# Multiplying gate rows into output weights instead of into results, in a two-block decoder kernel

## What was changed

The gate row is now multiplied into the weights, not into the product: since the gate is one value per output column, (h @ W) * gate = h @ (W * gate). For mixer 2, mixer 3 and the last down product, VectorE multiplies each landed piece of 128 x 1024 in place in `ring` before ScalarE takes its high part; a new semaphore `w_gated` counts the pieces. Eight multiplies stand in the head loop of mixer 2 (one per turn, after the head's scaling), eight in mixer 3's attention (after `nsa_finish` of groups 4 to 11), and 22 in the last down product (two pieces ahead). At those three hand-overs `part_added` adds a bank straight from PSUM to `x_tok`. Feed-forward 1 keeps the old hand-over. ScalarE and the output store now wait on the banks' release instead of `x_ready_v`, and the third gate row's load waits for the eight multiplies of mixer 2.

```diff
--- before.py
+++ after.py
...
@@ -706,14 +706,17 @@
         STAGE_KEYS = [tok_keys("mix1"), down_keys(0), tok_keys("mix2"), down_keys(1), tok_keys("mix3"), down_keys(2)]
         STAGE_Y = [y1, yf, y2, yf, y3, yf]
         HALF_FIRST = (0, 2, 4)
+        FOLDED = (2, 4, 5)
         PARTS, X_DONE, STAGE_DONE = [], {}, []
         for stage in range(6):
             order = [(half, t) for half in range(2) for t in range(NT)]
             PARTS.append(order if stage in HALF_FIRST else sorted(order, key=lambda part: part[1]))
             done = STAGE_DONE[-1] if STAGE_DONE else 0
-            for n, (half, t) in enumerate(PARTS[-1]):
-                X_DONE[stage, t, half] = done + (n + 1 if stage >= 2 else t + 1)
-            STAGE_DONE.append(done + (2 * NT if stage >= 2 else NT))
+            if stage not in FOLDED:
+                for n, (half, t) in enumerate(PARTS[-1]):
+                    X_DONE[stage, t, half] = done + (n + 1 if stage >= 2 else t + 1)
+                done += 2 * NT if stage >= 2 else NT
+            STAGE_DONE.append(done)
 
         def part_key(stage, half, t):
 
@@ -726,6 +729,10 @@
 
 
         RET_HALVINGS = HD.bit_length() - 1
+
+        GATED = [("mix2", 0, u, q) for u in range(2) for q in range(4)] + [("mix3", 2, u, q) for u in range(2) for q in range(4)] \
+            + [("down", 3, 2, k) for k in range(FT)]
+        GATED_AT = {(name, i, k): n + 1 for n, (name, _, i, k) in enumerate(GATED)}
 
         LAST_ORDER = [(2, 0), (2, 1), (3, 0), (3, 1), (2, 2), (3, 2), (2, 3), (3, 3)]
         OUT_STEPS = [("x", 0), ("x", 1), ("w", 0), ("x", 2), ("x", 3), ("w", 1), ("x", 4), ("x", 5), ("x", 6), ("x", 7)] \
@@ -789,7 +796,10 @@
 
             def load_gate(m):
 
-                pool.wait_ge(s["x_ready_v"], STAGE_DONE[m])
+                if m in FOLDED:
+                    pool.wait_ge(s["w_gated"], 8)
+                else:
+                    pool.wait_ge(s["x_ready_v"], STAGE_DONE[m])
                 pool.dma_start(row[:, m % 2, :], io["ada_b_2"][m, 2 * D:3 * D].partition_broadcast(P)).then_inc(s[f"gate_row_in{m % 2}"], 16)
 
             for i, (name, t) in enumerate([(name, t) for name in ROPED if name != "kk" for t in range(NT)]):
@@ -876,7 +886,10 @@
 
             def x_part_ready(stage, t, half):
 
-                act.wait_ge(s["x_ready_v"], X_DONE[stage, t, half])
+                if stage in FOLDED:
+                    evacuated(act, part_key(stage, half, t))
+                else:
+                    act.wait_ge(s["x_ready_v"], X_DONE[stage, t, half])
 
             def sqrt_table():
 
@@ -995,6 +1008,11 @@
                     a.activation(q_stage[:, kt], p, ACT.Identity, scale=q_gain[:, kt:kt + 1], bias=q_shift[:, kt:kt + 1])\
                         .then_inc(free(("xT", i, kt)), 1)
 
+            def weight_gated(name, i, k):
+
+                if (name, i, k) in GATED_AT:
+                    act.wait_ge(s["w_gated"], GATED_AT[name, i, k])
+
             def high(key, src, to=w_hi):
 
                 if key in highs:
@@ -1020,6 +1038,7 @@
             def out_weight(name, i):
 
                 w = arrived(act, (name, i // 4), ((i % 4) // 2,))
+                weight_gated(name, i // 4, i % 4)
                 high(((name, i // 4), i % 4), w[:, (i % 4) * PIECE:(i % 4 + 1) * PIECE])
 
             def up_out(i, u):
@@ -1064,11 +1083,13 @@
                         if u and q == 2:
                             up_silu(i, u - 1)
                 w = arrived(act, ("down", i, 0), (0,))
+                weight_gated("down", i, 0)
                 high(("down", i, 0), in_halves(w, 2, PIECE)[:, 0, 0])
                 for k in range(2):
                     hid_ready(act, i, 2 * FFN_UNITS - 3)
                     a.activation(hid_parts(k)[0], hid[:, k], ACT.Copy).then_inc(s["hid_hi"], 1)
                 up_first(i, FFN_UNITS - 1)
+                weight_gated("down", i, 1)
                 high(("down", i, 1), in_halves(w, 2, PIECE)[:, 0, 1])
                 up_silu(i, FFN_UNITS - 1)
                 if i < 2:
@@ -1078,6 +1099,7 @@
                     for k in range(k0, k0 + n):
                         if k == k0 + n // 2:
                             arrived(act, ("down", i, g), (1,))
+                        weight_gated("down", i, k)
                         high(("down", i, k), in_halves(w, n // 2, PIECE)[:, (k - k0) // (n // 2), (k - k0) % (n // 2)])
                         if k < 2:
                             continue
@@ -1356,7 +1378,8 @@
             norm(5)
             ffn(2)
             for t in range(NT):
-                x_part_ready(5, t, 1)
+                for half in range(2):
+                    x_part_ready(5, t, half)
                 act.dma_start(out[0, t * P:(t + 1) * P, :], x_tok[:, t]).then_inc(s["out_done"], 16)
             act.wait_ge(s["out_done"], 16 * NT)
 
@@ -1464,6 +1487,29 @@
                 if i != 2:
                     early_lows(i, slice(0, 1))
 
+            def gate_weights(n):
+
+                name, m, i, k = GATED[n]
+                for half in range(2):
+                    evacuated(dve, ("ada", m, 4 + half))
+                gate = row[:, m % 2, :]
+                if name == "down":
+                    g0 = next(g for g, (k0, n) in enumerate(down_groups) if k0 <= k < k0 + n)
+                    k0, n = down_groups[g0]
+                    h, at = (k - k0) // (n // 2), (k - k0) % (n // 2)
+                    w = in_halves(arrived(dve, ("down", i, g0), (h,)), n // 2, PIECE)[:, h, at]
+                else:
+                    w = arrived(dve, (name, i), (k // 2,))[:, k * PIECE:(k + 1) * PIECE].rearrange("p (k n) -> p k n", k=2)
+                    gate = bcast(gate[:, i * HALF:(i + 1) * HALF].unsqueeze(1), [P, 2, HALF])
+                v.tensor_tensor(w, w, gate, ALU.mult).then_inc(s["w_gated"], 1)
+
+            def part_added(stage, half, t):
+
+                key = part_key(stage, half, t)
+                p = filled(dve, key)
+                f = slice(half * HALF, (half + 1) * HALF)
+                v.tensor_tensor(x_tok[:, t, f], x_tok[:, t, f], p, ALU.add).then_inc(free(key), 1)
+
             def gated(stage, m, half, t):
 
                 key = part_key(stage, half, t)
@@ -1485,14 +1531,12 @@
                     early_lows(i, slice(0, 3))
                 if stage in HALF_FIRST:
                     for t in range(NT):
-                        gated(stage, m, 0, t)
-                        if t:
-                            gated_added(stage, 0, t - 1)
-                    gated_added(stage, 0, NT - 1)
+                        part_added(stage, 0, t)
                 for t in range(NT):
-                    if stage in HALF_FIRST:
-                        gated(stage, m, 1, t)
-                        gated_added(stage, 1, t)
+                    if stage in FOLDED:
+                        if stage not in HALF_FIRST:
+                            part_added(stage, 0, t)
+                        part_added(stage, 1, t)
                     else:
                         gated(stage, m, 0, t)
                         gated(stage, m, 1, t)
@@ -1654,6 +1698,9 @@
                     for mj in ada_after.get((i, u), []):
                         ada_sum(*mj)
                 w = arrived(dve, ("down", i, 0), (0,))
+                if i == 2:
+                    gate_weights(16)
+                    gate_weights(17)
                 low(("down", i, 0), in_halves(w, 2, PIECE)[:, 0, 0])
                 for k in range(2):
                     hid_low(i, k)
@@ -1673,6 +1720,8 @@
                         low(("down", i, k), in_halves(w, n // 2, PIECE)[:, (k - k0) // (n // 2), (k - k0) % (n // 2)])
                         if k >= 2:
                             hid_low(i, k)
+                        if i == 2 and k + 2 < FT:
+                            gate_weights(16 + k + 2)
                     for mj in ada_down.get(i, [])[g:g + 1]:
                         ada_sum(*mj)
 
@@ -2000,6 +2049,8 @@
                     after()
                     dve.wait_ge(s["ho_gated"], h + 1)
                     v.tensor_tensor(w, w, bcast(r.unsqueeze(2), [P, NT, P]), ALU.mult).then_inc(free(("ho", h)), 1)
+                if i < HH:
+                    gate_weights(i)
                 if i == HH + 2:
                     out_weight("mix2", 2)
                 if i >= 3:
@@ -2213,6 +2264,8 @@
                 v.tensor_tensor(n_tmp[:, g % 2].rearrange("p (q g d) -> p g q d", q=2, g=4), p.rearrange("p (g q d) -> p g q d", g=4, q=2),
                                 bcast(rden[:, g % 2].rearrange("p (q g) -> p g q", q=2).unsqueeze(3), [P, 4, 2, HD]),
                                 ALU.mult).then_inc(free(("nsa", "B", g)), 1)
+                if 4 <= g < 12:
+                    gate_weights(8 + g - 4)
 
             attention("nsa", lambda i: None, nsa_finish)
             out_parts(2, "mix3")
```

(2 more changed lines are left out.)

## The computation

```python
D_MODEL, SEQ, FFN_HIDDEN = 1024, 512, 2816

def second_block(x, c, ada_w, ada_b, ...):          # x: (1, 512, 1024)
    mods = jnp.einsum('bd,lde->lbe', jax.nn.silu(c), ada_w) + ada_b[:, None, :]
    for layer in range(2):
        shift, scale, gate = jnp.split(mods[2 * layer], 3, axis=-1)
        h = rms_norm_2(x, norm_mix[layer]) * (1 + scale[:, None, :]) + shift[:, None, :]
        y = hgrn2_mixer(h, ...) if layer == 0 else nsa_mixer(h, ...)   # each ends in: o.reshape(1, 512, 1024) @ w_out
        x = x + gate[:, None, :] * y
        shift, scale, gate = jnp.split(mods[2 * layer + 1], 3, axis=-1)
        h = rms_norm_2(x, norm_ffn[layer]) * (1 + scale[:, None, :]) + shift[:, None, :]
        a, b = jnp.split(h @ ffn_w_in[layer], 2, axis=-1)
        x = x + gate[:, None, :] * ((jax.nn.silu(a) * b) @ ffn_w_out[layer])
    return x
```

```python
    o = rms_norm_2(o, out_norm) * jax.nn.silu(g.reshape(B, S, HGRN_HEADS, HGRN_DV).astype(jnp.float32))
    return o.reshape(B, S, HGRN_D_VAL).astype(h.dtype) @ w_out
```

## Where the time went without the edit

| Engine or view | Busy, us | Share |
|---|---|---|
| TensorE matmuls | 2055.3 | 97% |
| VectorE | 1248.6 | 59% |
| ScalarE | 798.0 | 38% |
| GpSimd | 89.8 | 4% |
| chain that ended last: TensorE | | 83% |
| chain that ended last: VectorE | | 9% |
| chain that ended last: ScalarE | | 3% |

### One profiled run, no edit

How to read it: one execution, slowest core, us unless ns; L and a number is a source line. 1 busy time by engine, 2 the same in 40 slices (tenths; PEclk the granted TensorE clock), 3 DMA queues, 4 the chain that set the end, 5 groups by cost and what they waited for, 6 DMA issues and landing times.

```text
span 2111.5 us, 31238 instructions
## 1 busy us (share of the span) xinstructions
PE 2055.3 (97%) x12286; PEld 1686.3 (80%) x12286; DVE 1248.6 (59%) x2205; ACT 798.0 (38%) x1455; POOL 89.8 (4%) x103
## 2 busy tenths in 40 slices
PE   8999999999999999999999999999899899999998
PEld 7687688888888877788888888789767688888887
DVE  5577657777645449746555446566776756322334
ACT  4323643333324542244222232433456733222222
POOL 1024100000000002000000000001001200000000
PEclk9999999999999999999999999999999999999999
DMA  6221026555433232113656635322300025233221
GB/s 211 80 80 61 21 90 195 190 174 192 156 121 100 80 100 82 62 41 99 206 164 191 200 128 189 100 85 86 116 2 2 2 80 179 81 100 100 100 90 50
DMA packets 146700, 231.51 MB, mean 110 GB/s; under 512 B 7324, under 2 KB 83708, under 8 KB 146556
## 3 DMA queue, kind: packets, MB, share of 16 engines
q1 hardware_dynamic: 144300, 224.05, 32.8%
q0 software_dynamic: 864, 3.15, 0.5%
q10 hardware_dynamic: 1392, 2.33, 0.3%
HBM read 227.41 MB, written 2.10 MB: 109 GB/s over the span
## 4 chain that ended last, share of the span: by engine, by line
PE 83%; DVE 9%; ACT 3%; issue 3%; DMA 0%; POOL 0%; DVEq 0%; POOLq 0%; ACTq 0%; SPq 0%
PE ps L2347 11%; PE ps L2349 11%; PE ps L2348 11%; PE ps L2592 4%; PE ps L2374 4%; PE ps L2376 4%; PE ps L2375 4%; PE ps L2299 4%; PE ps L2301 4%; PE ps L2300 4%; PE ps L2590 3%; PE ps L2665 3%; PE ps L2430 2%; PE ps L2395 2%; PE ps L2407 2%
## 5 line engine op out<-in xcount | busy, mean ns | idle before, releaser
L1607 DVE TENSOR_TENSOR w_lo<-ring,w_hi 128x1024 fp32r<-128x1024 f32 (+4 forms) x362 | 376.8, 1043 | 694.2 <-ACT w_hi L1007 692.3
L1007 ACT ACTIVATE w_hi<-ring 128x1024 fp32r<-128x1024 f32 (+4 forms) x362 | 329.4, 912 | 964.7 <-PE ps L2349 467.0
L2347 PE MATMUL ps<-x_hi,w_hi 128*128 128x512 f32 x1056 | 415.9, 394 | 0.0
L2349 PE MATMUL ps<-x_hi,w_lo 128*128 128x512 f32 x1056 | 411.2, 389 | 0.0
L2348 PE MATMUL ps<-x_lo,w_hi 128*128 128x512 f32 x1056 | 410.8, 389 | 0.0
L2348 PEld LDWEIGHTS ps<-x_lo,w_hi 128*128 128x128 f32 x1056 | 198.3, 188 | 42.4 <-issue 1.9
L2347 PEld LDWEIGHTS ps<-x_hi,w_hi 128*128 128x128 f32 x1056 | 198.3, 188 | 42.3 <-issue 1.9
L2349 PEld LDWEIGHTS ps<-x_hi,w_lo 128*128 128x128 f32 x1056 | 198.2, 188 | 41.9
L2374 PE MATMUL ps<-w_hi,x_hi 128*128 128x512 f32 x480 | 187.6, 391 | 3.7 <-DVE x_hi L1683 3.7
L2376 PE MATMUL ps<-w_hi,x_hi 128*128 128x512 f32 x480 | 186.8, 389 | 0.0
L2375 PE MATMUL ps<-w_lo,x_hi 128*128 128x512 f32 x480 | 186.8, 389 | 0.0
(11 more groups left out here) (347 smaller groups left out, 3016.9 us busy)
## 6 DMA issues: line engine op xcount, KB each, us to landing
ring<-in_ada_w SPq DMA_DIRECT2D x48, 1024.0 KB, 5.2
ring<-in_ffn_w_in SPq DMA_DIRECT2D x88, 512.0 KB, 4.7
ring<-in_w_up SPq DMA_DIRECT2D x44, 512.0 KB, 4.8
ring<-in_ffn_w_out SPq DMA_DIRECT2D x20, 1024.0 KB, 4.9
ring<-in_hgrn_w_in SPq DMA_DIRECT2D x16, 1024.0 KB, 5.2
ring<-in_w_in SPq DMA_DIRECT2D x12, 1024.0 KB, 5.1
ring<-in_w_down SPq DMA_DIRECT2D x10, 1024.0 KB, 5.0
ring<-in_kv_ada_w SPq DMA_DIRECT2D x8, 1024.0 KB, 5.0
```

Of the source, the lines that this page charges most:

```text
L1007: a.activation(to[:, n % depth, 0:src.shape[-1]], src, ACT.Copy).then_inc(s["hi_done"], 1)
L1607: v.tensor_tensor(to[:, n % depth, 0:width], src, hi[:, n % depth, 0:width].bitcast(F32), ALU.subtract).then_inc(s["lo_done"], 1)
L2347: mm(bs[j], wh[:, k, c], x_hi[:, 2 * q + k], start=first, stop=False)
L2349: ins = mm(bs[j], wl[:, k, c], x_hi[:, 2 * q + k], start=False, stop=last)
```

## Timing with the edit

The edit hardly moved the run time (+0.45%).

With the change the kernel takes 2122.98 us (median of five runs, 2120.12 to 2128.57) against 2115.31 us before (five runs beside them); the ratio is 1.0045 with a 95% interval from 1.0034 to 1.0056, so 0.45% slower: about 9.5 us, between 7.2 and 11.8. The medians alone differ by 7.7 us, which lies inside that interval. The profiled execution took 2123.53 us, its span is 2121.6 us, 10.1 us more than the span before.

A forecast was written before the change was run, and what follows sets the result against it. It took a VectorE-ScalarE ring to bound mixer 2's head loop and a nearly full TensorE mixer 3's attention. Terms summed 8.0 + 4 - 4.5 = +7.5 us, giving 2121 us, range 2115 to 2127.

The forecast's parts named there:

- the gain at the mixers' hand-overs: Hand-overs of mixers 2 and 3: estimated gain 1.4 us each, since ScalarE's squares then hold the rest.
- Each multiply in mixer 2's head loop lengthens a ring of VectorE and ScalarE: Mixer 2's head loop: the first multiply hides behind matmuls, the other seven lengthen the ring 1.14 us each, 8.0 us.
- Eight multiplies behind finished groups of mixer 3's attention cost 0.5 us each: Mixer 3's attention, TensorE nearly full: about 0.8 us a group could be lost, 0.5 us taken on average, 4 us.
- The 22 multiplies of the last down product fit: Last feed-forward stage: the 22 multiplies fit, since VectorE idles 3.61 us before a subtraction.
- The hand-overs give 1.7 us at the end and 1.4 us at each mixer: Three hand-overs: VectorE's last addition ends 1.7 us earlier at the end, 1.4 us gained per mixer; 4.5 us together.
- The sum, +7.5 us: Whole kernel: head loop 8.0 plus attention 4 minus hand-overs 4.5 gives +7.5 us.
- The strongest other side: Attention and head loop: multiplies land in waits, only the gains are left, 2109 us; chance of a faster kernel 0.04.

## Looking back

### Why the prediction was right, and which of its terms were mis-sized

The main cause of the measured outcome is the place of 16 of the 38 new multiplies. Moving those 16 alone, with all the work kept, took the kernel from 0.45% slower than before (ratio 1.0045, 2122.98 us) to 0.19% faster (ratio 0.9981, 2112.24 us). The prediction was 2121 us, in a range from 2115 to 2127, and it had this cause; one term, the gain at the mixers' hand-overs, was too large and for the wrong reason.

- *Each multiply in mixer 2's head loop lengthens a ring of VectorE and ScalarE, 7 x 1.14 = 8.0 us.* Right: the loop took 38.44 us where it took 30.60, 7.84 more. A full turn went from 4.03 to 5.17 us. VectorE scales a head, multiplies a weight piece, then gates the next head; only then can ScalarE square it and take the root, for which VectorE waits 1.60 us. With the multiply between the gating and that wait, the loop took 30.59 us, VectorE's wait shrank to 0.47 us, and the kernel took 2117.35 us.
- *Eight multiplies behind finished groups of mixer 3's attention cost 0.5 us each, 4 us.* The sum was near, 4.82 us measured, but not its make-up, so that it came near was partly luck. The first seven cost 2.57 us together, 0.50 us in the first three and about 0.5 us each in the next four, where a head's scores have 256 columns. From the last multiplied group to the next one it was 7.27 us where it was 5.06, 2.21 more. TensorE idled 1.73 us for VectorE where it had idled 0.60, which makes 1.13 of it, the length of the multiply. The rest stands beside a granted clock of 0.59 from 1681 to 1685 us, where it was 1.00 before: eight matmuls took 1.23 us there instead of 0.71. The prediction had no term for the clock. In the half-turns that finish no group, where VectorE idled 1.35 to 1.73 us, the same eight cost nothing (136.38 us against 136.44 before), and the kernel took 2120.12 us.
- *The 22 multiplies of the last down product fit.* Right: the last feed-forward stage took 367.0 us without any multiply and with them.
- *The hand-overs give 1.7 us at the end and 1.4 us at each mixer.* The end gave 1.58 us. The two mixers gave 0.88 and 0.87: these terms were too large by half a microsecond each, and the prediction named the wrong limit: it let ScalarE's squares hold the rest. At mixer 2 the last addition ended 2.61 us earlier, but ScalarE then waited 2.25 us for TensorE's transposes in the next norm where it had waited 0.52. TensorE had become the limit, and 0.88 us was left.
- *The sum, +7.5 us.* The stretches of the two traces add up to 10.1 us: 7.84 + 4.82 - 0.88 - 0.87 - 1.58 = 9.33, and 0.77 us in stretches that the change does not touch. Against 9.33 the forecast was low by 1.8 us: 1.2 that the hand-overs did not give and 0.8 in the attention, less 0.2 in the loop. By the ratio of the timed runs the change costs about 9.5 us, but its interval, 7.2 to 11.8, holds the forecast as well.
- *The strongest other side, that the multiplies land in waits and only the gains are left, 2109 us.* That was not this kernel, but it describes the one with both groups moved into waits: 2112.24 us, by the ratio 4 us below the kernel before, and no different by ratio from a kernel without any multiply (2111.12 us).

The size of a multiply could have been had without a row too: the Trainium skill, "VectorE: DVE Perf Modes", section "The TRN2 errata", gives (N + 151)/0.96 ns for an fp32 addition of two tensors of N columns, which is an estimate of 1.224 us for 1024 columns. The trace agrees with 1.217 us; what the ring pays is the shorter time to the next start, 1.13 us.

### What to carry to other kernels

An engine that is 60% busy is not free at every place of its program: look for the ring that the place belongs to, and put extra work behind the operation that releases the other engine and ahead of the wait for its answer. The length of that wait, read from the idle time before the waiting instruction, is the budget: here 1.60 us held a multiply of 1.13 us at no cost, and 0.33 us did not. When work is taken off a hand-over, follow the chain to the next engine that will hold it: here VectorE was done 2.61 us earlier, and the next norm came 0.88 us earlier, because TensorE's own matmuls and transposes then filled that time.

### What the runs showed of the hardware that was not expected

- GpSimd's addition of 128x512 in the attention (L871) took 2.17 to 2.19 us, not 1.27, whenever VectorE's multiply had begun 0.16 to 0.17 us before it; with the multiplies moved away it took 1.27 us each time. GpSimd's busy time rose from 89.8 to 97.0 us by it, 8 x 0.9. None of these eight additions stands in the chain that ended last, and no engine is seen to wait for one; GpSimd idled over 4 us before each. The Trainium skill, "SBUF — State Buffer", section "SBUF: two separate sides", says that VectorE and GpSimd share a pair of ports as an exclusive lock for a whole instruction, when VectorE has two inputs in SBUF and GpSimd reads SBUF. The trace agrees: the addition ended 1.12 us after the multiply did (1678.11 + 1.22 = 1679.33, 1678.28 + 2.17 = 1680.45), nearly its own length of 1.27 us.
- TensorE's granted clock fell to 0.50, its 1.2 GHz level, from 1681 to 1683 us with the change, after a stretch of 4 us in which TensorE was busy 2.27 us, and to 0.57 on average over 4 us near the end of the slower head loop (933 to 937 us), after 4 us in which it was busy 1.74 us. In the loop it cost nothing that can be seen, since VectorE and ScalarE set the turn; behind the last multiply of the attention it was paid. From the end of the attention through mixer 3's output product, the same code took 58.76 us with such a fall and 57.15 without, about 1.6 us.
